# A chunked gated delta rule without w: each chunk multiplies k by the state and subtracts before the inverse is applied

### Which function is being tuned?

```python
kb = k * beta[..., None]
low = where(strict, einsum('nbhid,nbhjd->nbhij', kb, k) * decay, 0.0)
a_mat = low + eye(C)
rhs = concatenate([v * beta[..., None], kb * exp(gc)[..., None]], -1)
sol = triangular_solve(a_mat, rhs, lower=True, unit_diagonal=True)
u, w = sol[..., :dv], sol[..., dv:]
attn_intra = where(causal, einsum('nbhid,nbhjd->nbhij', q, k) * decay, 0.0)
q_dec = q * exp(gc)[..., None]
k_dec = k * exp(g_last[..., None] - gc)[..., None]

def step(S, xs):
    q_i, k_i, u_i, w_i, a_i, gl = xs
    v_new = u_i - einsum('bhcd,bhde->bhce', w_i, S)
    o = einsum('bhcd,bhde->bhce', q_i, S) + einsum('bhij,bhje->bhie', a_i, v_new)
    S = S * exp(gl)[..., None, None] + einsum('bhcd,bhce->bhde', k_i, v_new)
    return S, o
```

### What was edited?

`RW` (k times beta and the decay) and `WN` go, with the four products that made w, its copy on ScalarE and one product on VectorE. In each chunk but the first, TensorE now multiplies `kT` by `S` (into the bank columns that the state's product of the same chunk uses later), VectorE forms `bege * (k S) - RV` in place of `RV`, and TensorE multiplies the result by the inverse; ScalarE's copy of the values takes the sign back (`scale=-1.0`). The wait for the state moves ahead of these products, and the 22 filling products of the loop are spread anew: 3, then 3 + 3 in each later chunk, then 1, where it was 3, then 2 + 3, 2 + 3, 1 + 3, then 5. On VectorE `masked(0)` also comes ahead of the wait for `kt`.

```diff
--- before.py
+++ after.py
@@ -114,11 +114,11 @@
 
 SOLVE = ["c0"] + [f"{k}{m}" for m in range(BASE - 2, 0, -1) for k in "ca"]
 PE_AT, PE_N = numbered(["kk", "qk", "kt", "lt", "bc"] + levels(["tt"], ["vt"], inside=("tt",))
-                       + ["v0", "w", "S0", "v1", "S1", "v2", "S2", "v3", "o"])
-DVE_AT, DVE_N = numbered(["L", "Lb", "Lc", "R", *SOLVE, "T0", "A", "Rw", "P8", "kd", "T8", "P16", "T16", "P32", "Rv", "T32",
-                          "P64", "TT64", "S0", "S1", "S2"])
+                       + ["v0", "S0", "u1", "v1", "S1", "u2", "v2", "S2", "u3", "v3", "o"])
+DVE_AT, DVE_N = numbered(["L", "Lb", "Lc", "R", *SOLVE, "T0", "A", "P8", "kd", "T8", "P16", "T16", "P32", "Rv", "T32",
+                          "P64", "TT64", "S0", "u1", "S1", "u2", "S2", "u3"])
 O_AT, O_N = numbered(["o1", "sq lo", "og", "hi", "lo"])
-ACT_AT, ACT_N = numbered(["LT", *[f"TT{s}" for s in LEVELS], "v0", "w", "v1", "v2", "v3", "sq", "sq hi", "ln", "rms"])
+ACT_AT, ACT_N = numbered(["LT", *[f"TT{s}" for s in LEVELS], "v0", "v1", "v2", "v3", "sq", "sq hi", "ln", "rms"])
 DEC_AT, DEC_N = numbered(["DD", "DT", "er"])
 POOL_AT, POOL_N = numbered(["qd", "mA"])
 
@@ -238,9 +238,9 @@
         def pair(name, slot, shape=(P, NT, P)):
             return [place("uh", slot, f"{name}0", list(shape)), place("ul", slot, f"{name}1", list(shape))]
 
-        PB, ROW, KD, ER, DT, DD, LT, TM, TT, RW, RV, QD = (pair(n, i) for i, n in enumerate(
-            ["PB", "ROW", "KD", "ER", "DT", "DD", "LT", "TM", "TT", "RW", "RV", "QD"]))
-        WN, AT, LM = ROW, DT, DD
+        PB, ROW, KD, ER, DT, DD, LT, TM, TT, RV, QD = (pair(n, i) for i, n in enumerate(
+            ["PB", "ROW", "KD", "ER", "DT", "DD", "LT", "TM", "TT", None, "RV", "QD"]) if n)
+        AT, LM = DT, DD
         S_V = pair("SV", 12, (P, 2, P))
 
         v_tok = place("y", 0, "v_tok", [P, NT, D])
@@ -751,7 +751,8 @@
 
                 def values(n):
                     pe(f"v{n}")
-                    nc.scalar.activation(S_V[e][:, 1, :], X(e, 1)[:, n * P:(n + 1) * P], ACT.Copy).then_inc(d_act, 1)
+                    nc.scalar.activation(S_V[e][:, 1, :], X(e, 1)[:, n * P:(n + 1) * P], ACT.Copy,
+                                         scale=1.0 if n == 0 else -1.0).then_inc(d_act, 1)
 
                 if not more:
                     split_hi(act, C_GDN_IN, h, 7)
@@ -787,8 +788,6 @@
                     hold_hi(act, C_GDN_OUT + WS + 3, (o_dve, O_N * h))
                     ln_exp_set()
                 values(0)
-                pe("w")
-                nc.scalar.activation(WN[e][:, :, :], v3(X(e, 0)), ACT.Copy, scale=-1.0).then_inc(d_act, 1)
                 if more:
                     silu(h + 1, 1 - e, 2)
                     squared(h + 1, 1 - e, 1)
@@ -1266,9 +1265,8 @@
                 nc.vector.tensor_tensor(AT[e][:, :, :], v3(X(e, 1)), DT[e][:, :, :], ALU.mult).then_inc(d_dve, 1)
                 if first:
                     split_lo(dve, C_GDN_IN, h, 6)
+                masked(0)
                 pe("kt")
-                nc.vector.tensor_tensor(RW[e][:, :, :], v3(X(e, 2)), bc(bege), ALU.mult).then_inc(d_dve, 1)
-                masked(0)
                 nc.vector.tensor_tensor(KD[e][:, :, :], v3(X(e, 2)), bc(kdecs), ALU.mult).then_inc(d_dve, 1)
                 if not first:
                     normed(h - 1, 1 - e)
@@ -1311,11 +1309,20 @@
                         tap(h + 1, 2, j)
                 else:
                     hold_lo(dve, C_GDN_OUT + 7)
+                def against(n):
+
+
+                    pe(f"u{n}")
+                    rhs = RV[e][:, n, :]
+                    nc.vector.scalar_tensor_tensor(rhs, X(e, 0)[:, n * P:(n + 1) * P], bege[:, n, ds(h, 1)], rhs,
+                                                   ALU.mult, ALU.subtract).then_inc(d_dve, 1)
+
                 for n in range(NT - 1):
                     pe(f"S{n}")
                     S, new = S_V[e][:, 0, :], X(e, 0)[:, n * P:(n + 1) * P]
                     if n == 0:
                         nc.vector.tensor_copy(S, new).then_inc(d_dve, 1)
+                        against(1)
                         if more:
                             split_lo(dve, C_GDN_IN, h, 9)
                         decay("er")
@@ -1323,6 +1330,7 @@
                         own(f"S{n - 1}")
                         nc.vector.scalar_tensor_tensor(S, S, ER[e][:, n, P - 1:P], new, ALU.mult,
                                                        ALU.add).then_inc(d_dve, 1)
+                        against(n + 1)
                     if more and n == 1:
                         square_lo(h + 1, 1)
                 if more:
@@ -1856,31 +1864,24 @@
                 for n in range(NT):
                     c = slice(n * P, (n + 1) * P)
 
-                    ins = nc.tensor.matmul(X(e, 1)[:, c], TT[e][:, n, :], RV[e][:, n, :], start=True, stop=(n == 0))
                     if n > 0:
-                        fill((2, 2, 1)[n - 1])
-                        if n == 1:
-                            act("w")
                         dve(f"S{n - 1}")
-                        ins = nc.tensor.matmul(X(e, 1)[:, c], WN[e][:, n, :], S, start=False, stop=True)
-                    ins.then_inc(d_pe, 1)
+                        nc.tensor.matmul(X(e, 0)[:, c], kT[e][:, c], S, start=True, stop=True).then_inc(d_pe, 1)
+                        nc.tensor.matmul(X(e, 2)[:, c], S, QD[e][:, n, :], start=True, stop=False)
+                        fill(3)
+                        dve(f"u{n}")
+                    nc.tensor.matmul(X(e, 1)[:, c], TT[e][:, n, :], RV[e][:, n, :], start=True,
+                                     stop=True).then_inc(d_pe, 1)
+                    fill(3)
                     if n == 0:
-                        four(0, at(RW), at(TT))
-                        fill(3)
                         pool("mA")
-                    else:
-                        fill(3)
-
-                        nc.tensor.matmul(X(e, 2)[:, c], S, QD[e][:, n, :], start=True, stop=False)
                     act(f"v{n}")
                     if n < NT - 1:
-                        if n == 0:
-                            act("w")
                         nc.tensor.matmul(X(e, 0)[:, c], KD[e][:, n, :], V, start=True, stop=True)
                     nc.tensor.matmul(X(e, 2)[:, c], V, AT[e][:, n, :], start=(n == 0), stop=True).then_inc(d_pe, 1)
                     if more and n == 2:
                         square_sum(h + 1, 1 - e, 1)
-                fill(5)
+                fill(1)
                 assert done[0] == 12 * KT
                 if not more:
                     mean_square(h, e)
```

### Where does the old version spend its time?

One profiled execution on the slowest core, in us unless ns is written; L12 is line 12 of the kernel. 1 busy time (PEld: TensorE's weight loads), 2 busy tenths in 40 slices (PEclk: granted clock), 3 DMA queues, 4 the chain that ended last, 5 costly groups with the idle time before them and its releaser, 6 DMA issues.

```text
span 1404.3 us, 19981 instructions
## 1 busy us (share of the span) xinstructions
PE 1376.3 (98%) x7038; PEld 1134.5 (81%) x7038; DVE 868.5 (62%) x1374; ACT 639.8 (46%) x1041; POOL 70.7 (5%) x86
## 2 busy tenths in 40 slices
PE   8899999999999999999999999999999999999997
PEld 7688888888788888888888876766898888888886
DVE  4677777777486666666326547777677666664226
ACT  5676656666324444443222346566334444443111
POOL 3100000000000000000000011111000000000002
PEclk9999999999999999999999999999999999999999
DMA  6212212121223333333323311221223333343231
GB/s 204 60 53 69 69 45 52 53 68 60 61 61 90 90 104 90 105 108 128 120 90 105 91 45 46 60 75 45 91 61 91 104 92 102 90 132 122 90 105 60
DMA packets 157731, 118.92 MB, mean 85 GB/s; under 512 B 5898, under 2 KB 145644, under 8 KB 157676
## 3 DMA queue, kind: packets, MB, share of 16 engines
q1 hardware_dynamic: 157676, 118.17, 28.1%
HBM read 116.04 MB, written 2.11 MB: 84 GB/s over the span
## 4 chain that ended last, share of the span: by engine, by line
PE 91%; DVE 5%; ACT 2%; DMA 1%; issue 1%; SPq 0%; DVEq 0%; ACTq 0%
PE bank L1693 13%; PE bank L1694 13%; PE bank L1695 13%; PE bank L1708 11%; PE bank L1681 8%; PE bank L1683 8%; PE bank L1682 8%; PE bank L1770 3%; PE bank L2092 2%; PE bank L1768 1%; PE bank L2110 1%; PE bank L1777 1%; PE bank L2053 1%; PE bank L1659 1%; PE bank L1786 1%; PE bank L2104 1%
## 5 line engine op out<-in xcount | busy, mean ns | idle before, releaser
L375 DVE TENSOR_TENSOR w_lo<-raw,w_hi 128x1024 fp32r<-128x1024 f32 x188 | 230.1, 1225 | 223.8 <-ACT w_hi L364 205.8
L1693 PE MATMUL bank<-x_hi,w_hi 128*128 128x512 f32 (+1 forms) x912 | 347.2, 381 | 2.6 <-DVE x_lo L1061 1.9
L1695 PE MATMUL bank<-x_hi,w_lo 128*128 128x512 f32 (+1 forms) x912 | 340.0, 373 | 0.0
L1694 PE MATMUL bank<-x_lo,w_hi 128*128 128x512 f32 (+1 forms) x912 | 339.8, 373 | 0.0
L364 ACT ACTIVATE w_hi<-raw 128x1024 fp32r<-128x1024 f32 x176 | 184.6, 1050 | 153.1 <-PE bank L1683 130.4
L1693 PEld LDWEIGHTS bank<-x_hi,w_hi 128*128 128x128 f32 x912 | 171.9, 189 | 33.6 <-DVE x_lo L1061 2.4
L1695 PEld LDWEIGHTS bank<-x_hi,w_lo 128*128 128x128 f32 x912 | 171.7, 188 | 30.3
L1694 PEld LDWEIGHTS bank<-x_lo,w_hi 128*128 128x128 f32 x912 | 172.0, 189 | 29.4 <-issue 1.4
L1681 PE MATMUL bank<-w_hi,u_hi 128*128 128x512 f32 x416 | 163.8, 394 | 0.6 <-DVE w_lo L375 0.6
L1683 PE MATMUL bank<-w_hi,u_lo 128*128 128x512 f32 x416 | 162.0, 389 | 0.0
L1682 PE MATMUL bank<-w_lo,u_hi 128*128 128x512 f32 x416 | 161.9, 389 | 0.0
(11 more groups left out here) (292 smaller groups left out, 1991.3 us busy)
## 6 DMA issues: line engine op xcount, KB each, us to landing
raw<-in_ffn_w_up SPq DMA_DIRECT2D x88, 512.0 KB, 3.8
raw<-in_ffn_w_down SPq DMA_DIRECT2D x44, 512.0 KB, 3.4
raw<-in_gdn_w_in SPq DMA_DIRECT2D x32, 512.0 KB, 4.1
raw<-in_diff_w_in SPq DMA_DIRECT2D x24, 512.0 KB, 3.7
raw<-in_gdn_w_out SPq DMA_DIRECT2D x8, 512.0 KB, 3.5
raw<-in_diff_w_out SPq DMA_DIRECT2D x8, 512.0 KB, 3.4
x_tok<-in_x SPq DMA_DIRECT2D x4, 512.0 KB, 5.6
ROW<-decay_rows SPq DMA_DIRECT2D x8, 256.0 KB, 4.6
```

The source lines that it names most:

```text
L375: nc.vector.tensor_tensor(w_lo[:, s, :], raw[:, (base + r) % RAW, :], w_hi[:, s, :].bitcast(F32), ALU.subtract).then_inc(lo_ready, 1)
L1693: nc.tensor.matmul(out, hi, x_hi[:, k, cols], start=(k == 0), stop=False)
L1694: nc.tensor.matmul(out, hi, x_lo[:, k, cols], start=False, stop=False)
L1695: ins = nc.tensor.matmul(out, lo, x_hi[:, k, cols], start=False, stop=last)
```

### What were the times without the change?

| | us |
|---|---|
| median of 3 runs | 1406.9 |
| lowest, highest | 1406.07, 1408.09 |
| the profiled execution | 1406.08 |
| its span in the trace | 1404.3 |
| PE busy (matmuls) | 1376.3 (98%) |
| DVE busy | 868.5 (62%) |
| ACT busy | 639.8 (46%) |
| POOL busy | 70.7 (5%) |
| share of PE in the chain that ended last | 91% |

### Did it help?

Run time went up by 1.1%.

The changed kernel takes 1422.6 us (median of 4 runs, 1421.98 to 1423.84) against 1406.5 us before: ratio 1.0113, 95% interval 1.0099 to 1.0127. It is slower by 16 us, with 64 matmuls fewer (6974 for 7038; four products of two passes in each of eight heads).

A forecast was written before the change was run, and what follows sets the result against it. TensorE was taken to bound the gated-delta stage. Losses of 0.5 + 0.7 + 0.25 + 0.4 = 1.9 us per head, 13 us over seven heads, and about 1 us in the last gave 1420 us, range 1411 to 1429.

The forecast's parts named there:

- Ahead of chunk 1: State's copy stays behind three taps; k times S starts about 164.25 us, with more work left: 0.5 us net loss per head.
- Ahead of chunk 2: TensorE stands for the state's update on VectorE, 0.93 us round trip with 0.22 us of work: 0.7 us lost.
- Ahead of chunk 3: Same wait for the state's update, partly covered by the sums of squares (0.46 us): about 0.25 us lost.
- the norm of k: Behind the last chunk, 1.14 us less work covers this norm, which ends 0.72 us early: 0.4 us of wait.
- The subtraction: In each later chunk, its 0.93 us round trip hides behind its own passes, QD and three projection products (1.13 us).
- the sum of 1.9 us per head: Loss per head from the waits ahead of chunks 1, 2, 3 and for the norm: 0.5 + 0.7 + 0.25 + 0.4 us.
- Seven heads: All heads but the last, each taken to lose 1.9 us: 13 us in all.
- The last head: About 1 us lost in the eighth head, whose closing sums start later.
- The way to the other side: Taps release the state 1 us sooner, norm still hides, savings pay for the waits: 1404 us; faster 0.05.

The follow-up runs named there:

- the changed kernel with its cover moved: Changed kernel with the loop's 22 filling products dealt otherwise: 3, 1, 0 ahead of the state waits, 2 behind k times S, none at the end; 1419.2 us.

### Why was the prediction right, and where its terms were off?

The change was forecast to cost 13 us (1420 us, from 1411 to 1429, against the 1406.9 us known then) and cost 16.1: 1422.6 us against 1406.5, ratio 1.0113 (1.0099 to 1.0127).

**The main cause is lost cover, and it is shown.** The new order makes TensorE wait for the state immediately after the last product of the chunk before. Until then, the next chunk's product of inverse and values and one or two projection products stood in between. With that wait moved up in the old kernel and nothing else changed, the time rose by 13.2 us (ratio 1.0094, 1.0079 to 1.0110), and a steady head's period from 40.91 to 42.50 us. The changed kernel's period is 43.07 us.

**What was removed bought little.** The prediction booked the four products of w, 0.89 us per head, against the wait ahead of chunk 1, and said that this wait ends with three convolution taps on VectorE whatever TensorE saves. With w left out of the old kernel the time fell by 2.7 us (ratio 0.9977, 0.9968 to 0.9987), not by the 7 us that its passes take, and a steady head got 0.03 us shorter. With four such products put back into the changed kernel, the time was 1423.7 us, within the uncertainty of 1422.6, and the wait for the copy of the state went from 1.05 to 0.58 us. So the prediction's opening sentence, that whatever TensorE gains in a head's chunk loop moves the end, was wrong, though its sum didn't use it. An engine that is busy 100% of a stretch isn't therefore the only thing that sets its length: right behind it another chain ended almost at the same time.

**Term by term in one steady head**, from starts of products. Ahead of chunk 1, with two filling products and one small one more still to do: predicted 0.5, measured 0.47 us (from the loop's first product to the first that needs the state 3.00 us instead of 3.21, and 0.68 us more work behind it). Ahead of chunk 2: 0.7, measured 0.70. Ahead of chunk 3: 0.25, measured 0.24. For the norm of k: 0.4, measured 0.5. This last is a wait of 0.29 us ahead of the next head's first product and a pause of 0.2 us shortly before, which nothing in the profile releases: two filling products behind the last chunk take 0.75 us from start to start where 0.54 is usual. The two go together, as the norm ends 3.18 us after the last chunk's values were started on TensorE in both kernels (169.36 to 172.54 us, 176.56 to 179.74), whatever TensorE does in between. The subtraction was said to hide, and hid: it ends at 169.67 us, the product that needs it starts at 169.94, and TensorE has no recorded wait for it.

**What was missing** is the price of starting a stream again. A product behind a wait holds the next one up by 0.1 us: k times S starts at 168.69 us, the product behind it at 169.01, 0.32 us where 0.22 is usual. Three such restarts per head are new, behind the waits of chunks 1 and 3 and for the norm, 0.3 us; chunk 2's was there in the old kernel too. So the sum of 1.9 us per head came out at 2.2 in a steady head (43.07 less 40.91).

**Seven heads** took 300.35 us instead of 286.30 from the first loop's first product to the last one's: 14.1 us more, against the forecast 13. It is 2.1 to 2.2 us in five of them and 1.6 in the first and the sixth, whose taps take 2.32 us instead of 2.53. The seventh has such taps too and still lost 2.1; why, I haven't traced. That the total stayed near the forecast is in part luck: 0.3 us per steady head too little, and two heads taken for steady that were not. (The forecast's own terms also add up to 1421 us, not 1420.)

**The last head was sized too small.** About 1 us was forecast. From the loop's first product to the closing sums it took 12.72 us instead of 11.29, 1.4 us more: there no sum of squares covers the wait ahead of chunk 3, which is 0.44 us long, and the one ahead of chunk 2 is 0.86 us.

**Two differences between the two traced executions are no terms of the change.** The changed kernel's first loop starts 0.7 us later, because TensorE waited longer for the load of x, until 11.21 us instead of 10.47. Behind the last head's closing sums its granted TensorE clock was 0.52 from 394.5 to 397.9 us (all but its ends at the lower level, 1.2 GHz instead of 2.4), and products started every 0.43 us instead of 0.23: 1.6 us. TensorE had stood 1.4 and 0.2 us for those sums just before. The old kernel's clock was full at that place (378.2 to 384.5 us), and so was that of the changed kernel with its cover moved, behind the same 1.4 us wait. About 1 us of the difference went again later, without a traced cause. Together: 0.7 + 14.1 + 1.4 + 1.6 - 1.0 us are the 16.8 us between the two spans (1421.1 and 1404.3). In which other executions the clock fell there isn't on record, so up to 1.6 us of the 16.1 may be the clock and not the waits directly.

**The account of the 16.1 us** by medians: leaving w out -2.7, the early wait then +11.7 (to +9.0), dealing the filling products as the change does +4.5 (to +13.4), and what remains, +2.6: k times S with the subtraction in place of w times S, and VectorE's `masked(0)` earlier. The third step is what the prediction called the wait for the norm of k: the change takes four of the five filling products from the end of the loop to cover the subtraction, and they are missed ahead of the next head's first product. In the traces it takes 3.3 us in the first seven heads and 0.7 in the last; the load of x, 0.9 us later in the traced execution with the products dealt anew, is no part of it. The last step wasn't run alone; it is a difference between runs taken at different times, each against the old kernel.

**The way to the other side** was that the taps might release the state 1 us sooner. They didn't: with and without the change they start about 0.2 us behind the loop's first product and take 2.53 us in a steady head.

### What carries over to other kernels?

In an in-order queue the place of a wait is worth as much as the work: before an expression is rewritten to save products, list for each wait the round trip (here 0.92 us in a steady head from the last product of a chunk through VectorE's update to the next) and what independent work stands inside it in the new order. Work removed ahead of a wait that another engine releases is not time saved. Filling products are a fixed stock; each one that covers a new wait uncovers an old one.

### What did the runs show of the hardware?

TensorE after a wait: the first f32 product of two passes is followed by the next after 0.32 us instead of 0.22. The kernel before shows the same 0.1 us behind its chunk 2's state update. The weight loads (PEld) show what differs: in the stream a load is recorded 0.23 us ahead of its product (the load at 169.24 us belongs to the filling product that starts at 169.47); behind a wait both start together, at 168.69 us.

```profile
168.69 0.30 PEld L1869 LDWEIGHTS bank<-SV,kT 128*128 128x128 f32 x2 [1.24 <-DVE SV L1324]
168.69 0.49 PE L1869 MATMUL bank<-SV,kT 128*128 128x128 f32 x2 [1.05 <-DVE SV L1324]
168.90 0.30 PEld L1870 LDWEIGHTS bank<-QD,SV 128*128 128x128 f32 x2
169.01 0.39 PE L1870 MATMUL bank<-QD,SV 128*128 128x128 f32 x2
169.13 0.19 PEld L1716 LDWEIGHTS bank<-x_hi,w_lo 128*128 128x128 f32 x1
169.24 0.19 PEld L1716 LDWEIGHTS bank<-x_hi,w_hi 128*128 128x128 f32 x1
```

The Trainium skill, TensorE: Matmul & The Clock Gate, section Step-by-step: what each phase is for, says that TensorE pulls weight loads ahead of matmuls in flight so that the next weights load during the running one. The trace agrees: behind the wait no product is in flight, and there the 0.1 us shows. That the exposed load is the whole of the 0.1 us was not tested apart.

The clock behind a pause: in the traced execution of the changed kernel the granted clock fell to its lower level for 3.4 us, right behind TensorE's two waits for the last head's closing sums (1.41 and 0.23 us); the old kernel's waits there were 0.71 and 0.23 us, and its clock stayed full. One trace shows it and others with the 1.4 us wait don't, so the longer wait isn't shown to be the cause. Stretches of the changed and of the old kernel (stretch and length in us; busy time of TensorE's matmuls and weight loads, VectorE, ScalarE and GpSimd with their instructions; granted clock, DMA share, GB/s):

```profile
394.50:397.90 3.40, 3.40 (x10) 2.64 (x9) 1.81 (x3) 2.76 (x4) 0.00 (x0) 0.52 0.03 5
```

```profile
378.20:384.50 6.30, 6.30 (x30) 5.18 (x29) 1.89 (x4) 2.81 (x4) 0.00 (x0) 1.00 0.00 0
```
